# Second score products of two attention maps on 64 rows each

### Which function is being tuned?

```python
N_HEADS, HEAD_DIM, SEQ = 4, 64, 2048
q = q.reshape(B, S, N_HEADS, 2, HEAD_DIM)
k = k.reshape(B, S, N_HEADS, 2, HEAD_DIM)
...
sc = jnp.einsum('bqhmd,bshmd->bhmqs', qi, k).astype(jnp.float32) * scale
sc = jnp.where(allowed[None, None, None], sc + bias[None], -jnp.inf)
p = jax.nn.softmax(sc, axis=-1)
p = p[:, :, 0] - lam * p[:, :, 1]
return jnp.einsum('bhqs,bshv->bqhv', p.astype(v.dtype), v)
```

### What was edited?

For each pair, both maps' banks are claimed and their first products (high query, 128 rows) issued; then, for each 512-key block, the second product of map 0 on partitions 0 to 63 and that of map 1 on partitions 64 to 127, low query by high keys. The low-by-low product is left out. The low query is therefore copied into one half only, in 6 transfers for a step and not 8. In step 5 both maps' scores are issued ahead of the transposes, where map 1's came between them.

```diff
-FRONT = {2: 2, 3: 2, 4: 2, 5: 1, 6: 2, 7: 2}
+FRONT = {2: 2, 3: 2, 4: 2, 5: 2, 6: 2, 7: 2}
...
     def spread_turn(s):
-        return 16 * 4 * MAPS * (s // 2 + 1)
+        return 16 * 3 * MAPS * (s // 2 + 1)
...
-                    for r in range(2):
+                    for r in (0, 1) if part == 0 else (m,):
...
-        def score(s, b, m):
-
-            job = ("s", s, b, m)
-            out = claim(job)
-            if b == 0 and m == 0:
-                pe.wait_ge(q_spread[s % 2], spread_turn(s))
-
-                wait_drained(pe, ("k_t", ROW_TILES - 1))
-                pe.wait_ge(kt_lo_ready, column_turn(key_blocks(s) - 1, N_HEADS - 1) + 1)
+        def score(s, b):
+
+            outs = []
+            for m in range(MAPS):
+                job = ("s", s, b, m)
+                outs.append(claim(job))
+                if b == 0 and m == 0:
+                    pe.wait_ge(q_spread[s % 2], spread_turn(s))
+
+                    wait_drained(pe, ("k_t", ROW_TILES - 1))
+                    pe.wait_ge(kt_lo_ready, column_turn(key_blocks(s) - 1, N_HEADS - 1) + 1)
+                for half in range(PAIR):
+                    block = PAIR * b + half
+                    nc.tensor.matmul(outs[m][:, half * BANK:(half + 1) * BANK], q_parts[:, s % 2, m, 0, :],
+                                     keys[:, step_head(s), m, block * BANK:(block + 1) * BANK],
+                                     start=True, stop=False)
+
             for half in range(PAIR):
                 block = PAIR * b + half
-                for part in range(2):
-                    done = nc.tensor.matmul(out[:, half * BANK:(half + 1) * BANK], q_parts[:, s % 2, m, part, :],
-                                            keys[:, step_head(s), m, block * BANK:(block + 1) * BANK],
-                                            start=part == 0, stop=part == 1)
-            fills(done, job)
+                for m in range(MAPS):
+                    high = slice(m * HEAD_DIM, (m + 1) * HEAD_DIM)
+                    done = nc.tensor.matmul(outs[m][:, half * BANK:(half + 1) * BANK], q_parts[high, s % 2, m, 1, :],
+                                            keys[high, step_head(s), m, block * BANK:(block + 1) * BANK],
+                                            start=False, stop=True)
+                    if half == PAIR - 1:
+                        fills(done, ("s", s, b, m))
...
-            for piece in mine[:FRONT[s]]:
-                score(s, *piece)
+            for b in mine[:FRONT[s] // MAPS]:
+                score(s, b)
             turn_probs(s - 2, end=TURNED)
-            for piece in mine[FRONT[s]:]:
-                score(s, *piece)
+            for b in mine[FRONT[s] // MAPS:]:
+                score(s, b)
```

More of the change, by code:

```diff
@@ L2024, in _ @@
         for s in range(2):
-            for piece in pieces(s):
-                score(s, *piece)
+            for b in range(key_blocks(s) // PAIR):
+                score(s, b)
             token_rows("v", SEAM + s)
         for s in range(2, STEPS):
-            mine = pieces(s)
-            for piece in mine[:FRONT[s]]:
-                score(s, *piece)
+            mine = range(key_blocks(s) // PAIR)
+            for b in mine[:FRONT[s] // MAPS]:
+                score(s, b)
             turn_probs(s - 2, end=TURNED)
-            for piece in mine[FRONT[s]:]:
-                score(s, *piece)
+            for b in mine[FRONT[s] // MAPS:]:
+                score(s, b)
             turn_probs(s - 2, first=TURNED)
```

### What did one profiled run look like?

One profiled execution on the slowest core, in us unless ns is written; L12 is line 12 of the kernel. 1 busy time (PEld: TensorE's weight loads), 2 busy tenths in 40 slices (PEclk: granted clock), 3 DMA queues, 4 the chain that ended last, 5 costly groups with the idle time before them and its releaser, 6 DMA issues.

```text
span 409.1 us, 5521 instructions; the slowest of 8 cores (404.9 to 409.1 us)
## 1 busy us (share of the span) xinstructions
PE 398.2 (97%) x2075; PEld 338.9 (83%) x2075; DVE 281.0 (69%) x468; ACT 195.6 (48%) x296; POOL 58.4 (14%) x93
## 2 busy tenths in 40 slices
PE   9999999999999999999999999999999899999994
PEld 9999989888677888888888888888888788798783
DVE  3848999999899679736323163257458989989342
ACT  4737966846564343265044251212224876864120
POOL 0002303771020000300022020100000121323000
PEclk9999999999999999999999999999999999999998
DMA  8999865755967595100295412020120532666011
GB/s 233 318 343 316 274 219 199 207 164 168 282 209 218 195 285 203 54 2 0 50 346 170 130 51 89 15 67 10 53 77 26 163 122 70 214 179 225 10 53 52
DMA packets 23987, 61.98 MB, mean 152 GB/s; under 512 B 3084, under 2 KB 8472, under 8 KB 23832
## 3 DMA queue, kind: packets, MB, share of 16 engines
q1 hardware_dynamic: 22808, 60.32, 46.5%
q10 hardware_dynamic: 1152, 1.30, 1.3%
HBM read 55.31 MB, written 4.20 MB: 145 GB/s over the span
## 4 chain that ended last, share of the span: by engine, by line
PE 79%; DVE 8%; issue 4%; ACT 3%; DMA 3%; POOL 1%; SPq 0%; DVEq 0%; POOLq 0%; ACTq 0%
PE banks L1742 50%; PE banks L1854 16%; PE banks L1961 4%; PE banks L1771 3%; PE banks L1824 3%; DVE conv_out L1258 2%; PE banks L1981 2%; DVE scores L1354 2%; PE banks L1755 2%; DMA w_raw<-w_early 2%; DMA conv_back<-conv_spill 2%; DVE w_lo L1173 1%; ACT scores L1017 1%; ACT w_hi L782 1%; DVE probs L1384 1%
## 5 line engine op out<-in xcount | busy, mean ns | idle before, releaser
L1742 PE MATMUL banks<-kv_hi,x_parts 128*128 128x512 f32 x320 | 98.6, 389 | 0.0
L1742 PEld LDWEIGHTS banks<-kv_hi,x_parts 128*128 128x128 f32 x320 | 59.9, 188 | 12.3
L1742 PE MATMUL banks<-kv_lo,x_parts 128*128 128x512 f32 x160 | 62.3, 389 | 0.0
L1854 PE MATMUL banks<-x_parts,kv_hi 128*128 128x512 f32 x192 | 59.5, 391 | 0.0
L1173 DVE TENSOR_TENSOR w_lo<-w_raw,w_hi 128x1024 fp32r<-128x1024 f32 x36 | 43.2, 1220 | 9.0 <-ACT w_hi L782 6.7
L1258 DVE SCALAR_TENSOR_TENSOR conv_out<-conv_in,small_all,conv_out 128x256 f32<-128x256 f32 x120 | 49.0, 477 | 0.0
L782 ACT CAST w_hi<-w_raw 128x1024 fp32r<-128x1024 f32 x32 | 32.8, 1051 | 21.9 <-DMA w_raw<-w_early 21.7
L1854 PEld LDWEIGHTS banks<-x_parts,kv_hi 128*128 128x128 f32 x192 | 35.7, 188 | 7.5
L1854 PE MATMUL banks<-x_parts,kv_lo 128*128 128x512 f32 x96 | 37.4, 389 | 0.0
L1742 PEld LDWEIGHTS banks<-kv_lo,x_parts 128*128 128x128 f32 x160 | 30.0, 188 | 6.2
L1742 PE MATMUL banks<-w_hi,own_hi 128*128 128x512 f32 x80 | 32.0, 400 | 1.3 <-DVE w_lo L1173 1.3
(11 more groups left out here) (182 smaller groups left out, 759.5 us busy)
## 6 DMA issues: line engine op xcount, KB each, us to landing
w_raw<-w_early SPq DMA_DIRECT2D x32, 512.0 KB, 6.2
x_raw<-x_cols SPq DMA_DIRECT2D x16, 512.0 KB, 4.5
late_raw<-w_late SPq DMA_DIRECT2D x12, 512.0 KB, 5.2
kv_raw<-w_early SPq DMA_DIRECT2D x8, 512.0 KB, 13.5
rows_early<-x_rows SPq DMA_DIRECT2D x8, 512.0 KB, 4.4
rows_late<-x_rows SPq DMA_DIRECT2D x8, 512.0 KB, 6.3
w_raw<-w_early SPq DMA_DIRECT2D x8, 256.0 KB, 7.3
b_raw<-w_early SPq DMA_DIRECT2D x4, 512.0 KB, 13.7
```

What stands on the lines that cost most here:

```text
L1742: done = nc.tensor.matmul(out, a, w, start=first and part == 0, stop=last and part == 2)
L1854: done = nc.tensor.matmul(out.rearrange("p (a b n) -> p a b n", a=2, b=2), w[:, k, cols], x, start=k == 0 and part == 0, stop=k == KD - 1 ...
```

### How fast was the old version?

| what | before |
| --- | --- |
| time, median of 3 | 409.4 us (409.25 to 410.0) |
| span of the profiled execution, slowest core | 409.1 us (cores 404.9 to 409.1) |
| TensorE busy over the span | 398.2 us (97%) |
| VectorE busy over the span | 281.0 us (69%) |
| ScalarE busy over the span | 195.6 us (48%) |
| score products (L1961), 96 of them | 25.9 us busy, from 296.7 to 353.7 us |
| TensorE busy, 320 to 330 us | 8.42 us |
| VectorE busy, 320 to 330 us | 9.69 us |
| VectorE busy, 340 to 350 us | 9.68 us |

### Faster or slower?

Change in run time: +1.2%.

The changed kernel took 414.8 us (median of 4, 414.28 to 415.2) beside 409.7 us (409.25 to 410.29) of the kernel before on the same chip: a ratio of 1.0119, with a 95% interval of 1.0101 to 1.0137. It is slower by about 5.1 us.

A forecast was written before the change was run, and what follows sets the result against it. TensorE was taken to set the pace in steps 0 and 1, VectorE from step 2. The start's gain, absorbed waits and shorter scores about cancel, leaving step 6's loss: about +1.0 us, 410.4 us, between 408.6 and 411.8 us.

The forecast's parts named there:

- TensorE gains 0.45 us a pair, 0.9 us for steps 0 and 1.: Scores: side-by-side half-array products take six slots in place of eight, 0.45 us less a pair; surely 0.9 us on the path.
- VectorE loses 1.1 us in each second block of steps 2, 3 and 6, since map 0 is readable only 1.40 us after map 1 is drained.: Second blocks of steps 2, 3 and 6: VectorE idles about 1.4 us where it idled 0.25 to 0.3, 1.1 us each.
- The losses of steps 2 and 3 fall into a wait of 1.89 us for ScalarE.: At VectorE's 1.89 us wait for ScalarE: it mostly absorbs the losses of steps 2 and 3, less the start's gain.
- Shorter scores in steps 4 and 5 cancel the rest.: Scores of steps 4 and 5: their shortening about cancels what the ScalarE wait leaves of the earlier loss; no separate size.
- Step 6's loss has no slack behind it, and step 7's second block carries it into the tail.: Step 6's second block: its 1.1 us loss stays, as step 7's second block waits for VectorE and the tail follows.

### Why was the prediction wrong?

**The main cause of the slower time** is the joint claim of both maps' score banks, with the order of the products that it brings: all first products ahead of any second one. (Claim and order were not tried apart.) With the old order put back in the second blocks alone, and the 64-row products kept in the other 8 of 12 pairs, the kernel took 410.2 us in place of 414.8; with the new order and no 64-row product at all it took 415.1, and the kernel before 409.4 to 409.7. VectorE's wait for the scores of a second block went from about 0.3 to 1.6 us in three steps.

The prediction said 410.4 us (408.6 to 411.8) and slower as the likeliest; it is slower, by 5.1 us and so five times the forecast 1.0 us. The direction came for the reason that it gave, the waits in the second blocks; the step that failed is the slack that was to absorb those of steps 2 and 3, and the gains counted for TensorE did not come. Step by step:

- *TensorE gains 0.45 us a pair, 0.9 us for steps 0 and 1.* Mis-sized: the gain was about 0.02 us a pair. The half-array products do stand side by side: four take 0.66 us to the next product's start, a turn of the array included, where four full ones take 0.91. But each turn of the array between 128 and 64 rows cost 0.21 us, shown by a kernel in the old order with 64-row products that do not stand side by side: it made four turns a pair, lost 0.84 us a pair by them and took 415.7 us. Two turns give back what two slots save. The Trainium skill, page "TensorEngine Tiling (Array Packing)", section Key Properties, says that changing the tiling mode drains TensorE. The trace fits this: the weight loads stand idle for 0.35 us ahead of the first 64-row product and start with it, where those of the full-row products start 0.22 us ahead of theirs.
- *VectorE loses 1.1 us in each second block of steps 2, 3 and 6, since map 0 is readable only 1.40 us after map 1 is drained.* The mechanism is right, the size a little small: 1.27 to 1.36 us on core 0. From drained to readable it took 1.59 us (315.69 to 317.28 on the slowest core), about the 1.40 us and one turn of the array (0.21 us). The Trainium skill, page "TensorEngine Tiling (Array Packing)", section PSUM Bottleneck, says that tiling speeds up TensorE but not the draining of PSUM. For the draining the trace agrees: VectorE took 1.22 us on average for a map's pair of a first block, before and after.
- *The first blocks.* The prediction had no term for them. Map 0 waits for map 1's first products there as well, and VectorE's waits grew by 0.65 us in step 2 and 0.44 us in step 6 on core 0.
- *The losses of steps 2 and 3 fall into a wait of 1.89 us for ScalarE.* This step failed, and with it most of the sum. The 1.89 us were those of one core, on which TensorE had been held for 1.04 us ahead of step 4's scores; what held it stays open. The other seven had 0.61 to 0.72 us. Nor was that slack: it stayed at 0.55 us when everything ahead came later. ScalarE's exponential there stands behind copies of transposes, these behind TensorE, and TensorE behind VectorE's subtraction of the maps, for which it waits 0.51 us in the changed kernel at step 2's transposes. So, as the rows read, the delay comes round to this wait by a loop of engines, and the wait moved along with it; no run took the wait away by itself. On core 0 VectorE's waits for scores had grown by 3.27 us in steps 2 and 3, and the scores of step 5 came 3.19 us later after the start of step 0's than before: next to nothing had been absorbed.
- *Shorter scores in steps 4 and 5 cancel the rest.* They gained 0.06 us: on core 0 VectorE began step 5's scores 7.23 us after step 4's, where it was 7.29 us. By the first point TensorE had hardly anything to pass on.
- *Step 6's loss has no slack behind it, and step 7's second block carries it into the tail.* Right: TensorE waits there for each map's drain, and the tail begins 5.60 us later on core 0.

Counted on core 0 from the start of step 0's scores: the prediction left about nothing of gains and losses at the start of step 6's scores, and they came 3.34 us later. From there to the tail it counted about 1.0 us, and it was 2.26 us: VectorE's waits grew by 1.36 us in step 6's second block and by 0.44 us in its first, and the rest was not taken apart. So the larger part of what was not foreseen is the delay of steps 2 and 3, most of which the prediction thought absorbed.

What stays when only the second blocks go back to the old order (0.8 us by the time, 1.46 us from step 0's scores to the tail on core 0) lies near the longer waits of the first blocks, 1.32 us in sum; whether these are all of it was not tried, nor was the new placing of step 5's scores by itself.

### What carries over to other kernels?

Where two buffers are filled and drained in turn, an order that completes them together takes the alternation away: count the time from the last drain to the first full buffer, not the producer's work. Packing products into parts of the array pays only if it saves more slots than its turns cost; here two saved slots of 0.226 us met two turns of 0.21 us, so longer runs in one shape should pay, which no run here tried. Before a wait is called slack, look at it on all cores, and follow what released it back to see whether the delay that it is to absorb comes round to it.

### What did the runs show of the hardware?

A 64-row product costs no less TensorE time by itself: in the old order, with no two side by side, two of them took as long from start to next start (0.65 us, 296.63 to 297.28, one turn included) as four side by side with one turn (0.66 us, 305.20 to 305.86). A turn between 128-row and 64-row products cost 0.21 us, the mean of both directions (four turns took 0.84 us), in a stretch where nothing else held TensorE. The weights for the new shape were not loaded ahead of it:

```profile
303.98 0.87 PEld L1962 LDWEIGHTS banks<-keys,q_parts 128*128 128x128 f32 x4
305.20 0.30 PEld L1970 LDWEIGHTS banks<-keys,q_parts 64*128 64x128 f32 x4 [0.35 <-issue]
305.86 0.30 PEld L1742 LDWEIGHTS banks<-kv_hi,x_parts 128*128 128x128 f32 x2 [0.36 <-issue]
```

These are the weight loads of the changed kernel around step 1's scores: the loads for the first products start ahead of them (303.98 for 304.20), those for the 64-row ones with them (305.20), and those of the next 128-row product again only with it.
